# An encoder block on eight cores: normalised tiles turned by transposing DMAs instead of TensorE, and V projected ahead of k and q

**Profiler page.** How to read it: one execution, slowest core, us unless ns; L and a number is a source line. 1 busy time by engine, 2 the same in 40 slices (tenths; PEclk the granted TensorE clock), 3 DMA queues, 4 the chain that set the end, 5 groups by cost and what they waited for, 6 DMA issues and landing times.

```text
span 2384.2 us, 37547 instructions; the slowest of 8 cores (2350.7 to 2384.2 us)
## 1 busy us (share of the span) xinstructions
PE 2131.1 (89%) x12806; PEld 1070.2 (45%) x13040; DVE 1032.8 (43%) x1470; ACT 893.9 (37%) x1424; POOL 678.3 (28%) x681
## 2 busy tenths in 40 slices
PE   3788787688879869999999999999999999999796
PEld 1344444355545534444444444444444444444343
DVE  3567777355764624315315314323423423423423
ACT  3466886143445452304304314313313313322312
POOL 3352334653574233004104104203203202302103
PEclk9999999899999979999999999999999999999898
DMA  6637898588677556533742743643553553553250
GB/s 176 194 115 194 195 211 172 130 160 162 132 154 159 132 181 236 177 146 133 234 159 110 237 166 124 208 183 140 182 207 141 160 212 127 169 187 141 97 168 36
DMA packets 90441, 390.20 MB, mean 164 GB/s; under 512 B 9488, under 2 KB 36112, under 8 KB 61456
## 3 DMA queue, kind: packets, MB, share of 16 engines
q1 hardware_dynamic: 82000, 350.55, 44.0%
q0 software_dynamic: 8256, 37.23, 11.4%
HBM read 370.44 MB, written 67.11 MB: 184 GB/s over the span
## 4 chain that ended last, share of the span: by engine, by line
PE 75%; DMA 8%; issue 5%; DVE 4%; POOL 3%; ACT 3%; SPq 2%; DVEq 0%; ACTq 0%; POOLq 0%
PE bank L1117 19%; PE bank L1129 18%; PE bank L1143 5%; PE bank L1155 4%; PE bank L1079 4%; PE bank L1074 4%; PE bank L944 3%; PE bank L854 3%; PE bank L930 3%; DMA s_cs<-cs_keep 3%; PE bank L1087 2%; DMA y_keep<-s_yst 2%; DMA s_xb<-x 2%; PE bank L909 1%; PE bank L864 1%
## 5 line engine op out<-in xcount | busy, mean ns | idle before, releaser
L1117 PE MATMUL bank<-s_cT,s_slot 128*128 128x512 bf16 x2007 | 442.5, 380 | 2.3 <-issue 0.2
L1129 PE MATMUL bank<-s_slot,s_uT 128*128 128x512 bf16 x2001 | 440.9, 379 | 2.5
L1117 PEld LDWEIGHTS bank<-s_cT,s_slot 128*128 128x128 bf16 x2048 | 200.8, 98 | 242.7 <-issue 2.2
L1129 PEld LDWEIGHTS bank<-s_slot,s_uT 128*128 128x128 bf16 x2048 | 200.4, 98 | 241.6
L787 POOL TENSOR_SCALAR s_stat<-s_stat 128x1 f32<-128x1 f32 x96 | 26.9, 280 | 958.7 <-ACT s_junk L1337 955.4
L1629 DVE TENSOR_TENSOR s_uT<-s_sg 128x512 bf16<-128x512 f32 x256 | 177.3, 693 | 276.9 <-ACT s_sg L1373 276.9
L1337 ACT ACTIVATE s_junk<-s_hh 128x1024 bf16<-128x1024 f32 x96 | 101.3, 1056 | 485.5 <-DVE s_hh L1607 453.1
L1607 DVE TENSOR_TENSOR s_hh<-bank,s_hh 128x512 f32<-128x512 f32 x128 | 88.4, 690 | 435.6 <-PE bank L1129 384.0
L1373 ACT ACTIVATE s_sg<-bank 128x512 f32<-128x512 f32 x256 | 152.8, 597 | 299.5 <-PE bank L1117 297.8
L710 POOL TENSOR_TENSOR s_AB<-s_t 128x512 bf16<-128x512 f32 x96 | 169.3, 1784 | 165.0 <-DVE s_t L1514 125.7
L930 PE MATMUL bank<-s_aT,s_wdl 128*128 128x512 bf16 x723 | 183.6, 399 | 27.3 <-DVE s_t L1514 16.2
(11 more groups left out here) (108 smaller groups left out, 2707.6 us busy)
## 6 DMA issues: line engine op xcount, KB each, us to landing
s_slot<-wSb SPq DMA_DIRECT2D x192, 1024.0 KB, 6.0
wSb<-wS POOLq DMA_DIRECT2D x24, 1024.0 KB, 13.2
s_cs<-cs_keep SPq DMA_DIRECT2D x48, 512.0 KB, 5.6
s_xb<-x SPq DMA_DIRECT2D x32, 512.0 KB, 4.6
s_hh<-x SPq DMA_DIRECT2D x8, 2048.0 KB, 21.1
out<-s_hh SPq DMA_DIRECT2D x32, 512.0 KB, 9.9
s_bias<-rpbx SPq DMA_DIRECT2D x8, 1472.0 KB, 12.8
aT_keep<-s_aT SPq DMA_DIRECT2D x8, 1024.0 KB, 8.6
```

Source lines behind the costliest of these rows:

```text
L1117: m = e.matmul(bk[:, :], lhsT=wu[:, fc % 4, kc, :], rhs=cT[:, kc, :], start=(kc == 0), stop=(kc == 7))
L1129: m = e.matmul(bks[tt][:, :], lhsT=uT[:, fc, tt * 128:(tt + 1) * 128], rhs=wd[:, k, :], start=(fc == 0), stop=(fc == 31))
```

**Old kernel.**

| what | value |
|---|---|
| time, median of 3 runs (lowest to highest) | 2380.53 us (2374.22 to 2390.51) |
| the profiled execution: its own time | 2385.25 us |
| span of its slowest core (fastest core) | 2384.2 us (2350.7 us) |
| TensorE / VectorE / ScalarE / GpSimd busy, share of the span | 89% / 43% / 37% / 28% |
| TensorE busy in 40 to 160 us (stage 1) | 87.9 of 120 us |
| TensorE busy in 1040 to 2180 us (seven of the eight groups) | 1134.1 of 1140 us |
| DMA share, 40 to 160 us and 1040 to 2180 us | 0.43 to 0.65, and 0.49 |

**Computes.**

```python
a = rms_norm(h, g_mix)
qa, ka, va, qd, kd, vd, gate_na, gate_dil = split(a @ w_in)
y_na  = neighborhood_attention(qa, ka, va, rpb)           # 8 heads, 8 x 16 window on a 64-wide grid
y_dil = dilated_attention(rotary(qd), rotary(kd), vd)     # 12 heads in 3 groups
mixed = sigmoid(gate_na) * (y_na @ w_branch_na) + sigmoid(gate_dil) * (y_dil @ w_branch_dil)
h = h + mixed @ w_out
c = rms_norm(h, g_mlp);  h = h + square(relu(c @ w_up)) @ w_down
e = rms_norm(h, g_ple);  h = h + sigmoid(e @ w_ple_gate) * (p @ w_ple_proj)
return rms_norm(h, g_final)
```

**Patch.** The TensorE transposes of `an`, `c` and `e` and the copies out of their banks go. ScalarE's queue issues one transposing DMA of 128x1024 bf16 per tile, straight from `an` or `cn` into `aT` or `cT`. `an` and `cn` get three buffers instead of two. `p` comes turned from the host and is loaded straight into two `pT` buffers. Bank 7 joins the ring `ps` of the last stage (8 banks instead of 7). In slots 0 to 8 of stage 1 V is projected ahead of k and q, which move from steps 0 and 1 of a slot to steps 1 and 2, and their copies out from steps 0 and 1 to steps 2 and 3. The mask of the dilated attention serves as the squares' waste tile, and is loaded at slot 10 instead of 3.

```diff
@@ sync: p, and the mask
-                if m == 3:
+                if m == 10:
                     e.dma_start(out=dmask[:], in_=dmask_d[:, :])...
-                w.wait_ge("ptr", g - 1)
-                e.dma_start(out=pb[:], in_=p_d[g * 512:(g + 1) * 512, :].rearrange("(t p) n -> p t n", p=128)).then_inc(
+                w.wait_ge("pp_end", g - 2)
+                e.dma_start(out=pT[g % 2][:], in_=p_d[:, g * 512:(g + 1) * 512].rearrange("(k p) s -> p k s", p=128)).then_inc(
...
@@ TensorE, stage 1
-            for t in range(4):
-                transpose_norm(t)
...
-                    if m < 8:
-                        if i < 2:
-                            proj("kq"[i], m, 2)
-                    elif m < N_NA:
+                    if 8 <= m < N_NA:
                         proj("kkqq"[i], m, i % 2)
                     if 1 <= m < 9:
                         proj_v(m - 1, i)
-                    if m < 7:
-                        transpose_norm(4 * (m + 1) + i)
+                    if m < 8 and i in (1, 2):
+                        proj("kq"[i - 1], m, 2)
...
@@ TensorE, last stage
                     branches(g, c)
-                    if 2 <= c <= 5:
-                        transposes("ctr", "c", g - 1, c - 2)
-                    if c == 6:
-                        p_transposes(g - 1)
...
-                    if g > 0:
-                        transposes("etr", "e", g - 1, tt)
...
@@ ScalarE, stage 1
-            def norm_out(t):
-                b = PJ + pj.held("T", t)
-                w.wait_ge("T", t)
-                e.copy(out=aT[:, :, t * 128:(t + 1) * 128], in_=banks[b]...)
+            def turn_norm(t):
+                w.wait_ge("an", t)
+                e.dma_start(out=aT[:, :, t * 128:(t + 1) * 128], in_=an[anr.held(t)][:], transpose=True).then_inc(
+                    aT_in[t % 3].up(("aT", t), ("free", "an", t), by=16), 16)
...
-                    if m < 8 and i == 1:
+                    if m < 8 and i == 3:
                         q_out(m)
...
                     if m < 7:
-                        if i % 2:
-                            norm_out(4 * (m + 1) + i)
+                        turn_norm(4 * (m + 1) + i)
                         norm_square(4 * (m + 1) + i + 2)
...
@@ ScalarE, last stage
-            def evac(key, kind, g, tt):
-                w.wait_ge(key, g, tt)
+            def turn(kind, g, tt):
+                i = cnr.held(kind, g, tt)
+                w.wait_ge("cn", kind, g, tt)
                 if kind == "c":
                     w.wait_ge("ple_end", g - 1)
                 else:
                     w.wait_ge("up_end", g)
-                e.copy(out=cT[:, :, tt * 128:(tt + 1) * 128], in_=ptr_b.rearrange("p (c j) -> p c j", c=8)).then_inc(
-                    act_done.up(("cT", kind, g, tt), ("free", "psT", key, g, tt)), 1)
+                e.dma_start(out=cT[:, :, tt * 128:(tt + 1) * 128], in_=cn[i][:], transpose=True).then_inc(
+                    cT_in[i].up(("cT", kind, g, tt), ("free", "cn", kind, g, tt), by=16), 16)
...
@@ VectorE, stage 1
-                    if m < N_NA and i == (0 if m < 8 else 1):
+                    if m < N_NA and i == (2 if m < 8 else 1):
                         k_out(m)
...
-                        if i % 2 == 0:
-                            norm_out(4 * (m + 1) + i)
```

More of the change, by code:

```diff
@@ L159, in _prep_shared @@
     sh["rpbx"] = np.ascontiguousarray(tab.reshape(8, 128, 4 * NA_TAB))
-    sh["ident_bf"] = np.eye(128, dtype=f32).astype(ml_dtypes.bfloat16)
     half = 32
@@ L250, in build_program @@
     x_d = din("x", [SEQ, D], F32)
-    p_d = din("p", [SEQ, 256], F32)
+    p_d = din("p", [256, SEQ], F32)
     pos_d = din("pos", [1, SEQ], I32)
     cst_d = din("cst", [128, 4], F32)
-    identb_d = din("ident_bf", [128, 128], BF16)
     dmask_d = din("dmask", [128, 1024], BF16)
@@ L282, in build_program @@
         banks = [es.enter_context(nc.psum_tensor(f"bank{i}", [128, 512], F32)) for i in range(8)]
-        ptr_b = banks[7][:, :].bitcast(BF16)
-        identb = sb(es, "identb", [128, 128], BF16)
         cst = sb(es, "cst", [128, 4], F32)
@@ L303, in build_program @@
                     xb = [sb(phf, f"xb{i}", [128, D], F32) for i in range(3)]
-                    junk = sb(phf, "junk", [128, D], BF16)
-                    an = [sb(phf, f"an{i}", [128, D], BF16) for i in range(2)]
+                    an = [sb(phf, f"an{i}", [128, D], BF16) for i in range(3)]
                     gmix = sb(phf, "gmix", [128, D], F32)
@@ L354, in build_program @@
         yg = sb(es, "yg", [128, 6, 512], BF16)
-        pT = sb(es, "pT", [128, 2, 512], BF16)
-        pb = sb(es, "pb", [128, 4, 256], BF16)
-        cn = [sb(es, f"cn{i}", [128, D], BF16) for i in range(2)]
+        pT = [sb(es, f"pT{i}", [128, 2, 512], BF16) for i in range(2)]
+        cn = [sb(es, f"cn{i}", [128, D], BF16) for i in range(3)]
         sg = [sb(es, f"sg{i}", [128, 512], F32) for i in range(4)]
@@ L379, in build_program @@
         qkd_in = [sem(f"qkd_in{i}") for i in range(8)]
-        ident_in = sem("ident_in")
+        aT_in = [sem(f"aT_in{i}") for i in range(3)]
         wpost_in = [sem(f"wpost_in{i}") for i in range(3)]
@@ L386, in build_program @@
         yg_in = sem("yg_in")
-        pb_in = sem("pb_in")
+        pT_in = [sem(f"pT_in{i}") for i in range(2)]
+        cT_in = [sem(f"cT_in{i}") for i in range(3)]
         h_in = [sem(f"h_in{i}") for i in range(2)]
@@ L399, in build_program @@
         xr = Ring("x", 3, at)
-        anr = Ring("an", 2, at)
+        anr = Ring("an", 3, at)
         kr = Ring("k", 6, at)
@@ L413, in build_program @@
         SC, OB, PJ = 0, 3, 6
-        ps = Ring("ps", 7, at)
-        psT = Ring("psT", 1, at)
-        cnr = Ring("cn", 2, at)
+        ps = Ring("ps", 8, at)
+        cnr = Ring("cn", 3, at)
         sgr = Ring("sg", 4, at)
@@ L518, in sp_program @@
             load_norm_x(0)
-            e.dma_start(out=identb[:], in_=identb_d[:, :]).then_inc(ident_in.up(("ident",), by=16), 16)
             e.dma_start(out=gmix[:], in_=grows_d[0:1, :].partition_broadcast(128)).then_inc(gmix_in.up(("gmix",), by=16), 16)
@@ L792, in load_p @@
             def load_p(g):
-                w.wait_ge("ptr", g - 1)
-                e.dma_start(out=pb[:], in_=p_d[g * 512:(g + 1) * 512, :].rearrange("(t p) n -> p t n", p=128)).then_inc(
-                    pb_in.up(("pb", g), by=16), 16)
+                w.wait_ge("pp_end", g - 2)
+                e.dma_start(out=pT[g % 2][:], in_=p_d[:, g * 512:(g + 1) * 512].rearrange("(k p) s -> p k s", p=128)).then_inc(
+                    pT_in[g % 2].up(("pT", g), by=16), 16)
             def gates(g):
@@ L833, in pe_program @@
             w = Waiter(e, at)
[L834 to L842, removed]
             def proj(which, c, part):
@@ L1045, in first_bank @@
                 i = ps.take(w, *value)
-                if ps.n <= 7:
+                if ps.n <= 8:
                     ring, j = (sc, i - SC) if i < OB else (ob, i - OB) if i < PJ else (pj, i - PJ)
@@ L1049, in first_bank @@
                 return banks[i]
[L1051 to L1067, removed]
             def gate(g, c):
@@ L1160, in ple @@
                         for kc in range(2):
-                            m = e.matmul(bk[:, :], lhsT=pT[:, kc, tt * 128:(tt + 1) * 128], rhs=wPP[:, kc, hf * 512:(hf + 1) * 512],
+                            m = e.matmul(bk[:, :], lhsT=pT[g % 2][:, kc, tt * 128:(tt + 1) * 128], rhs=wPP[:, kc, hf * 512:(hf + 1) * 512],
                                          start=(kc == 0), stop=(kc == 1))
@@ L1169, in pe_program @@
                     gates(g + 1)
[L1170 to L1173, removed]
                 up(g)
@@ L1177, in pe_program @@
                     wout(g + 1)
-                else:
-                    for tt in range(4):
-                        transposes("etr", "e", g, tt)
                 ple(g)
@@ L1190, in norm_square @@
                     w.wait_ge("square", t - 1)
-                    e.activation(out=junk[:], in_=xb[xr.held(t)][:], func=AF.Square, scale=1.0 / 32.0, accum_out=ss[:, t:t + 1]).then_inc(
+                    e.activation(out=dmask[:], in_=xb[xr.held(t)][:], func=AF.Square, scale=1.0 / 32.0, accum_out=ss[:, t:t + 1]).then_inc(
                         act_done.up(("square", t)), 1)
-            def norm_out(t):
-                b = PJ + pj.held("T", t)
-                w.wait_ge("T", t)
-                e.copy(out=aT[:, :, t * 128:(t + 1) * 128], in_=banks[b][:, :].bitcast(BF16).rearrange("p (c j) -> p c j", c=8)).then_inc(
-                    act_done.up(("aT", t), ("free", "pj", "T", t)), 1)
+            def turn_norm(t):
+                w.wait_ge("an", t)
+                e.dma_start(out=aT[:, :, t * 128:(t + 1) * 128], in_=an[anr.held(t)][:], transpose=True).then_inc(
+                    aT_in[t % 3].up(("aT", t), ("free", "an", t), by=16), 16)
             def q_out(c):
@@ L1277, in act_program @@
                 norm_square(t)
-                if t >= 2 and t % 2 == 1:
```

(18 more changed lines are left out.)

**Estimate beforehand.** TensorE was taken to limit the last stage but not to be full in stage 1. Gains of 28 + 12 = 40 us gave about 2340 us, set to 2345 us for contention and issuing; range 2312 to 2395 us, 8 times in 10.

**Outcome.** Change in run time: -0.89%.

The changed kernel takes 2359.61 us in the median of 10 runs (2343.95 to 2371.7), against 2380.85 us before; the ratio is 0.9911 with a 95% interval of 0.9883 to 0.994, so 21 us or 0.9% less.

What follows compares the result with a forecast made beforehand.

Steps and rivals of the forecast that it cites:

- less a little: Whole kernel: a little of the 40 us gain taken off for DMA contention and ScalarE's issuing, about 2340 to 2345 us.
- TensorE's time in the last stage: Last stage, TensorE full: removing 63 transposes of 0.45 us each takes 28 us off the end.
- the last group: Last stage's end: only here the latency shows; four normalisations and one landing take about today's 10.9 us, so nothing counted.
- The landing: Transposing DMA of 256 KB: estimated 4 to 6 us from plain loads; a landing of 6 us is hidden before the last group.
- 12 us gained in stage 1: Stage 1: 32 turns cost TensorE 14 us, k and q wait 18.9 us for aT; part becomes landing wait, 12 us gained.
- DMA at a share of 0.49 in the last stage had room: Last stage: the DMA engines, at a share of 0.49, have room for the turns.
- The rival outcome: Turns land after about 20 us, 14 hand-overs stall TensorE some 10 us each: about 2480 us; slower by over 1%: 0.19.

**Why the prediction was right on the last stage and wrong on stage 1.**

The prediction was 2345 us, a gain of 28 us in the last stage and 12 us in stage 1, less a little; 2359.61 us was measured, 21 us less than before. That lies inside the stated range of 2312 to 2395 us, although one of the two terms had the wrong sign.

**Main cause of the gain: TensorE's time in the last stage, as forecast.** TensorE was full there (1134.1 of 1140 us), so the transposes' 63 x 0.45 = 28 us were expected to come off the end. The stage, from the first `up` to the last matmul of `ple`, went from 1405.8 to 1375.4 us, 30.4 us less. A group in the middle of it takes 179.57 us instead of 183.59: 4.02 us less, which is nine turns at 0.45 us. With the turns moved in this stage alone and stage 1 as before, the kernel took 2343.45 us (ratio 0.9844, interval 0.9782 to 0.9905): the last stage carries the whole gain.

**That 28 and 30.4 us lie so close is in part luck.** Five of the 63 turns counted come before the first `up`; the other 58 make 26 us. The remaining 4 us come from the last group, where nothing had been counted: its gap ahead of `up` went from 21.9 to 19.25 us, and from its `up` to the end of `ple` it takes 137.8 us instead of 138.9 on the slowest cores.

**The landing, the time from a turn's issue until its tile has arrived, was forecast well.** No row of the trace before had a transposing DMA; from plain loads of 512 and 1024 KB (4.6 and 6.0 us) an estimate of 4 to 6 us was made. Turns landed in 4.2 us in the last stage and 5.8 us in stage 1, in the median. In the last stage seven of eight groups hide it.

**The step that failed: 12 us gained in stage 1.** It took the 14 us of TensorE's transposes and part of an 18.9 us wait of k and q for `aT` as time to be had, in a stage where TensorE was busy only 87.9 of 120 us. The 14 us did come free: up to the last V projection, where stage 1's projections end, TensorE is busy 115.4 us instead of 129.4. But its idle time rose by 21 us, from 62.4 to 83.5: k and q now wait 63.7 us for `aT`, more than the 18.9 us and the transposes' own 25.6 us wait for `an` together. So the last V projection ends at 198.0 us instead of 193.2. With stage 1 put back to TensorE's transposes and the old order it ends at 192.8 us, and the kernel takes 2343.45 us, 16 us less than with the whole change. These two times come from different sessions, and their intervals of the ratio overlap slightly. Over all cores of all executions counted, the mean span is 2339.3 us with the whole change (80 spans) and 2327.8 us with stage 1 put back (32 spans). So stage 1's part of the change gives back 5 us by the mark, read in one trace of each kernel (the changed kernel's was the fastest of its ten), and 11 to 16 us by the times, which rest on more executions.

**What stands in its place is two changes that need each other.** The four combinations of turn and order, by the end of the last V projection and by the ratio to the kernel before (the last stage turns by DMA in all four):

| | k, q first | V first |
|---|---|---|
| turned on TensorE | 192.8 us, 0.9844 | 205.2 us, 0.9886 |
| turned by DMA | 239.4 us, 1.0051 | 198.0 us, 0.9911 |

DMA turns in the old order cost 47 us: TensorE waits 114.6 us for landings, and the whole kernel is slower than before (interval 1.0021 to 1.0082). V first fills that wait and takes back 41 us. But V first by itself costs 12 us. Part of that is that k and q leave their two PSUM banks a step later, so that V's matmuls wait 23.9 us for these copies; against it a wait for `aT` of 17.8 us goes, and TensorE's idle time rises by 7 us in all, so the rest of the 12 us stays open. With V first, the two ways to turn differ by 7 us at the mark, while their ratios lie within each other's intervals. The prediction saw none of this: it priced the turn as a landing that is partly hidden, and the order not at all.

**How much of the loss is traffic stays open.** The prediction said that DMA at a share of 0.49 in the last stage had room, which held, but did not look at stage 1, where the turns raise the share from 0.43 to 0.65 up to 0.90 to 0.96. With 16 unused transposing DMAs, half of stage 1's number, added to TensorE's turns, the last V projection ended 5.7 us later, at a share of 0.93 to 0.97. That is far below the 47 us of the old order, but as much as the whole change loses at this mark; it holds ScalarE's time for issuing them too. In the changed kernel the loads of `x` land in 5.6 us instead of 4.6 and hold ScalarE's squares for 60.8 us instead of 27.7, and no run tells how much of that is traffic. With the turns issued by SyncE instead of ScalarE the last V projection ended at 200.2 us, no earlier, so taking the issue off ScalarE gains nothing.

The rival outcome, turns that land after 20 us and stall 14 hand-overs in the last stage, did not come: after 900 us TensorE waited for turned tiles twice, 24.1 us in all, both times in the last group.

**What to carry to other kernels.**

Work taken off a full engine came off the end at its price here (4.02 us a group for nine turns); the same work taken off an engine that often waits freed 14 us of its time and brought 21 us of waiting, since a longer latency stood in the chain that it waits for. When a transfer replaces a step of such a chain, try the order around it with it, and time the two in all four combinations: here each alone lost more than both together. The share of a queue in one stage says nothing of another stage where it is to carry more.

**What the runs showed of the hardware.**

In this trace a transposing DMA takes the DMA engines longer per byte than plain copies. Queue q10 holds the turns alone: 7.0% of 2342.9 us is 164 us for 96 turns of 256 KB, or 1.7 us of all 16 engines each; queue q1 takes 44.5%, 1043 us, for 350.52 MB, or 0.78 us for as many bytes. The Trainium skill, "Advanced Engine Details and Errata", section "X-Bar Transpose (TRN2)", says that transpose DMAs are as fast as regular DMAs. This trace doesn't agree: the turns took 2.2 times as long per byte. Their packets are 25.18 MB over 101376, 248 bytes on average, and those of q1 350.52 MB over 81856, some 4280 bytes; whether the turning or the small packets cost the time isn't shown.

Issuing one also holds the issuing queue. The profile lists the turns' issue on ScalarE's queue (shortest, median and longest in ns): never under 1.2 us, a little longer than ScalarE's copy of 1.0 us that it replaced, and up to 8 us in stage 1, where SyncE's issue of a plain load of `x` takes 0.33 us in the median:

```profile
L1295 ACTq DMA_TRANSPOSE s_cT<-s_cn x64: 1246/1249/5155, 929.2 to 2311.1; - x64
```

```profile
L1144 ACTq DMA_TRANSPOSE s_aT<-s_an x32: 1247/1292/8080, 13.8 to 166.7; - x32
```

```profile
L425 SPq DMA_DIRECT2D s_xb<-x x32: 327/328/834, 1.1 to 156.6; - x32
```
